# One program instead of two, with block 1's output rows, the sample sums and the second gate behind block 0's rows

### What is the reference?

```python
def ada_params(c, w_ada, b_ada):
    m = jnp.einsum('bd,de->be', jax.nn.silu(c), w_ada) + b_ada
    return jnp.split(m[:, None, :], 6, axis=-1)

def peer_block(xb, w_q, sub_keys, expert_u, expert_v):
    tb = xb.shape[0]
    q = jnp.einsum('td,de->te', xb, w_q).reshape(tb, PEER_HEADS, 2, D_HALF)
    s = jnp.einsum('thpc,hpkc->thpk', q, sub_keys).astype(jnp.float32)
    sv, si = lax.top_k(s, PEER_TOPK)
    ...  # cv, ci: the best 16 of the 256 pair sums of each head; expert = i1 * N_KEYS + i2
    g = jax.nn.softmax(cv, axis=-1).reshape(tb, PEER_HEADS * PEER_TOPK)
    act = jax.nn.gelu(jnp.einsum('tkd,td->tk', expert_u[expert], xb).astype(jnp.float32),
                      approximate=False)
    w = (g * act).astype(xb.dtype)
    return jnp.einsum('tk,tkd->td', w, expert_v[expert])

def layer(x, c, conv_prefix, ...):
    sh1, sc1, gt1, sh2, sc2, gt2 = ada_params(c, w_ada, b_ada)
    h = rms_norm(x, g_pre_mix) * (1 + sc1) + sh1
    p = jnp.einsum('bld,de->ble', h, w_in)
    b_gate, c_gate, hc, u, v = jnp.split(p, ...)
    yc, conv_state = short_conv_mixer(b_gate, c_gate, hc, conv_prefix, conv_w)
    ys, v_rows = chunk_sgu(u, v, sgu_norm_g, w_s, b_s)
    mix = jnp.einsum('ble,ed->bld', jnp.concatenate([yc, ys], axis=-1), w_out)
    x = x + gt1 * rms_norm(mix, g_post_mix)
    h2 = rms_norm(x, g_pre_ffn) * (1 + sc2) + sh2
    x = x + gt2 * rms_norm(peer_ffn(h2, w_q, sub_keys, expert_u, expert_v), g_post_ffn)
    return x, conv_state, v_rows
```

### What does the change do?

The two programs of instructions become one: `begin` and `mix_and_peer` return their engines' parts, and each engine runs one behind the other. Nothing else holds an engine between them than the semaphores that it waits on; the constants of the second part are made at the start. TensorE does block 0's output rows first, then the sample sums, half of the second gate, block 0's first query, the rest of the second gate, the second query, and then block 1's output rows. The second gate's weights, four transfers of 1 MB, go to other buffers. Query weights come in four transfers, each once its space is free. VectorE makes block 1's `x1` rows after its sixth product. The diff, its core (the body of `mix_and_peer`, otherwise the same, moves one level out):

```diff
-        begin(nc, t, scratch, hold, held)
-        mix_and_peer(nc, t, scratch, hold, held, spare)
+        opening = begin(nc, t, scratch, hold, held, ctx)
+        main = mix_and_peer(nc, t, scratch, hold, held, spare, ctx)
+        block = ctx.enter_context(nc.Block())
+        ...
+        @block.gpsimd
+        def _(pool):
+            main["constants"](pool)
+            opening["gpsimd"](pool)
+            main["gpsimd"](pool)
+        ...
+        @block.tensor
+        def _(pe):
+            main["tensor"](pe, opening["tensor"](pe))
 ...
-        FEEDS = MODS * KD // 2
+        FEEDS = (MODS - 1) * KD // 2
 ...
             sp.wait_ge(b_done, CB)
-            sp.wait_ge(projected, 5)
-            for part, cols in enumerate((slice(0, 2 * QCOLS), slice(2 * QCOLS, HEADS * QCOLS))):
-                sp.dma_start(w_q[:, :, cols], ...).then_inc(held["wq_landed"][part], 16)
-            sp.wait_ge(stored, 16 * QUADS * 5)
-            sp.wait_ge(mod_stored, 16 * (QUADS + 1))
 ...
+            sp.wait_ge(v_done, 2)
+            sp.wait_ge(projected, 5)
+            load_queries(0)
+            sp.wait_ge(u_done, G)
+            load_gate2(0)
+            load_gate2(1)
+            sp.wait_ge(c_done, CB)
+            load_queries(1)
+            sp.wait_ge(h_done, CB)
+            load_gate2(2)
+            load_gate2(3)
+            sp.wait_ge(b_done, CB)
+            load_queries(3)
+            sp.wait_ge(ada_done, FEEDS + KD // 2)
+            load_queries(2)
+            sp.wait_ge(ada_added, MODS)
+            ...  # the second gate's rows of mod are stored
 ...
     in begin, TensorE, at its end
-            for k in range(KD):
-                for j in range(QUADS):
-                    cols = w_out[:, k, :].rearrange("p (n j c) -> p n j c", j=QUADS, c=P)[:, :, j, :]
-                    last = pe.matmul(ps_o[Q * j:Q * j + Q, :, :], s_yT[:, k, :], cols, start=(k == 0), stop=(k == KD - 1))
-            last.then_inc(summed, 1)
+            pe.wait_ge(c_copied, CB)
             out_rows_of(0, ps_n, o_done)
-            pe.wait_ge(c_copied, CB)
-            out_rows_of(1, ps_m, o_done)
 ...
     in mix_and_peer, TensorE, at its start
-            turn(0)
             pe.wait_ge(const_done, CONSTS)
-            for hd in range(2):
-                for f, of in head_parts(hd):
-                    f(of)
-            rows_back(0)
+        opening["sample_sums"]()
+        opening["gate2"](0)
+        opening["gate2"](1)
+        opening["total"](1)
+        turn(0)
+        queries(0)
+        opening["total"](2)
+        turn_queries(0)
+        scores(0)
+        opening["gate2"](2)
+        opening["gate2"](3)
+        for f, of in head_parts(1):
+            f(of)
+        rows_back(0)
+        opening["rows_of_1"]()
 ...
     in mix_and_peer, ScalarE
-            std(ps_m[:, :], first, first_std)
+        opening["out_std"]()
+        opening["sums_squared"]()
+        opening["x1_std"]()
+        opening["root"](1)
             turn(0)
+        opening["x1_squared"]()
             keep_head(0)
 ...
                 for found in found_in(n - 1):
                     keep_picked(found)
+            if n == 0:
+                act.wait_ge(out_rows_done, 2)
+                act.wait_ge(stored, 16 * 4 * 5)
+                std(ps_m[:, :], first, first_std)
 ...
     in mix_and_peer, VectorE
-            first_x1()
+        opening["block_x1"]()
...
+        opening["sample_x1"]()
+        opening["sample_h2"]()
             search(0)
-            dve.wait_ge(x1std_done, 2)
-            do(dve.reciprocal(r1[:, 1:2], x1stat[:, 1, 1:2]))
+        opening["gate2_row"]()
             search(1)
 ...
                 for k in range(WIDE):
                     product(WIDE * n + k, ps_x[:, :], dot[:, n % 2, k:k + 1], dots_done)
+                if n == 0 and k == 5:
+                    first_x1()
+                if n == 0 and k == 8:
+                    dve.wait_ge(x1std_done, 2)
+                    do(dve.reciprocal(r1[:, 1:2], x1stat[:, 1, 1:2]))
```

More of the change, by code:

```diff
@@ L139, in begin @@
         mod = sb("mod", [P, 2 * MODS, P])
+        s_x = sb("s_x", [P, PER, P])
+        s_h = sb("s_h", [P, PER, P])
+        s_hT = sb("s_hT", [P, KD, Q])
+        s_y = sb("s_y", [P, PER, P])
+        s_yT = s_hT
+        s_x1 = sb("s_x1", [P, PER, P])
+        s_h2 = s_h
+        stat = sb("s_stat", [P, 3, 3])
+        eps = sb("s_eps", [P, 1])
+        same_row = sb("same_row", [P, QUADS, Q])
+        ostat = sb("f_ostat", [P, 3])
+        x1stat = sb("f_x1stat", [P, 2])
+        c_act = sb("c_act", [P, D])
+        key_rows = [c_rows, c_act]
         gains = sb("gains", [P, 3, PER, P])
@@ L266, in begin, with sync @@
         CONSTS = 9 + 2
-        FEEDS = MODS * KD // 2
-        @block.sync
-        def _(sp):
+        FEEDS = (MODS - 1) * KD // 2
+        def sync(sp):
             def load_ada(n):
@@ L364, in _, with scalar @@
                 pool.dma_start(sample_rows(scratch["h2"], j), s_h2[Q * j:Q * j + NS, :, :]).then_inc(stored, 16)
-        @block.scalar
-        def _(act):
+            pool.wait_ge(stored, 16 * QUADS * 5)
+        def scalar(act):
             own = Steps(act, f_act)
@@ L462, in _, with out_std, sums_squared, x1_std @@
             features(3, 2, 3)
[L463 to L475, removed]
+            def out_std():
+                act.wait_ge(o_done, 1)
+                std(ps_n[:, :], y_junk[:, :], ostat, ostd_done)
+            def sums_squared():
+                act.wait_ge(summed, 1)
+                square(ps_o, s_x1, 1)
+            def x1_std():
+                act.wait_ge(x1_done, 1)
+                std(x_rows[0][:, :], y_junk[:, :], x1stat, x1std_done)
+            def x1_squared():
+                act.wait_ge(row_step, SAMPLE_X1)
+                square(s_x1[:, :, :], s_h2, 2)
+            return {"out_std": out_std, "sums_squared": sums_squared, "x1_std": x1_std, "x1_squared": x1_squared, "root": root,
+                    "own": own}
+        def tensor(pe):
             def ada(n):
@@ L834, in _ @@
             convolved(3)
[L835 to L850, removed]
@@ new lines, in sample_x1 @@
+            def sample_x1():
+                dve.wait_ge(root_done, 2)
+                dve.wait_ge(mod_step, 3)
+                do(dve.reciprocal(stat[:, 1, 2:3], stat[:, 1, 1:2]))
+                do(dve.scalar_tensor_tensor(out=s_x1[:, :, :], in0=ps_o, scalar=stat[:, 1, 2:3], in1=row(GATE1),
+                                            op0=ALU.mult, op1=ALU.mult))
+                do(dve.tensor_tensor(s_x1[:, :, :], s_x1[:, :, :], s_x[:, :, :], ALU.add))
+                assert own.n == SAMPLE_X1
@@ new lines, in sample_h2, with gate2_row @@
+            def sample_h2():
+                dve.wait_ge(root_done, 3)
+                do(dve.reciprocal(stat[:, 2, 2:3], stat[:, 2, 1:2]))
+                do(dve.scalar_tensor_tensor(out=s_h2[:, :, :], in0=s_x1[:, :, :], scalar=stat[:, 2, 2:3], in1=row(SCALE2),
+                                            op0=ALU.mult, op1=ALU.mult))
+                do(dve.tensor_tensor(s_h2[:, :, :], s_h2[:, :, :], row(SHIFT2), ALU.add))
+                assert own.n == SAMPLE_H2
+            def gate2_row():
+                add_bias(GATE2)
@@ L865, in mix_and_peer @@
+            return {"block_x1": block_x1, "sample_x1": sample_x1, "sample_h2": sample_h2, "gate2_row": gate2_row,
+                    "own": pass_own}
+    return {"sync": sync, "gpsimd": gpsimd, "scalar": scalar, "tensor": tensor, "vector": vector}
+def mix_and_peer(nc, t, scratch, hold, held, spare, outer):
     URING = 6
@@ new lines, in sb, with sem @@
+    def sb(name, shape, dt=F32):
+        return outer.enter_context(nc.sbuf_tensor(name, shape, dt))
+    def sem(name):
+        return outer.enter_context(nc.semaphore(name))
+    w_ring = [sb(f"w_ring{i}", [P, KD // 2, 2 * P]) for i in range(2)]
+    dev_z = sb("dev_z", [P, 2 * (2 + PASS)])
+    v_dev = dev_z[:, 0:2 * PASS].rearrange("p (g b c) -> p g b c", g=2, b=2)
+    v_norm = sb("v_norm", [P, 2, 2, P])
+    sq = [v.rearrange("p g b c -> p (g b c)") for v in (v_dev[:, :, :, :], v_norm[:, :, :, :])]
@@ new lines, in mix_and_peer @@
+    c_sb = sb("c_sb", [P, 2, PASS])
+    z = dev_z[:, :].rearrange("p (i n) -> p i n", i=2)
+    shift1_f, scale1_f, gate1_f, shift2_f, scale2_f = [feature[:, n, :] for n in range(5)]
+    u_rows = spare + [sb(f"u_rows{s}", [P, D]) for s in range(URING - 1, len(spare) - 1, -1)][::-1]
+    h2T_main = sb("h2T", [P, KD, P])
+    v_rows = [v_all[:, s * D:(s + 1) * D] for s in range(RING)]
+    q_sb = sb("q_sb", [P, QCOLS])
+    qT_sb = sb("qT_sb", [P, QCOLS])
+    s_sb = sb("s_sb", [P, 2, KEYS])
+    s_less = sb("s_less", [P, 2, KEYS])
@@ new lines, in mix_and_peer @@
+    top_v = sb("top_v", [P, 2, TOPK])
+    top_i = sb("top_i", [P, 2, TOPK], U32)
+    top_f = sb("top_f", [P, 2, TOPK])
+    cand = sb("cand", [P, TOPK, TOPK])
+    cand_less = sb("cand_less", [P, CAND])
+    pair_v = sb("pair_v", [P, TOPK])
```

(255 more changed lines are left out.)

1959 lines of the change are left out of this document (849 added, 1110 removed).

### Where does the old version spend its time?

One profiled execution on the slowest core, in us unless ns is written; L12 is line 12 of the kernel. 1 busy time (PEld: TensorE's weight loads), 2 busy tenths in 40 slices (PEclk: granted clock), 3 DMA queues, 4 the chain that ended last, 5 costly groups with the idle time before them and its releaser, 6 DMA issues.

```text
span 3060.3 us, 28074 instructions
## 1 busy us (share of the span) xinstructions
PE 1807.8 (59%) x9033; PEld 911.2 (30%) x9033; DVE 1957.5 (64%) x5181; ACT 407.9 (13%) x1087; POOL 1980.1 (65%) x2119
## 2 busy tenths in 40 slices
PE   6974767765666766556667654545545545544335
PEld 3743334332233433223334321222222221211001
DVE  1258666656666765666666566677777777777442
ACT  1022010021211101120110210101101111110001
POOL 0036666666666666676666667777777777776775
PEclk9987788876787878678887865676777766667657
DMA  9769999999999999999999999999999999999998
GB/s 338 257 242 378 406 406 406 406 403 413 405 400 405 407 406 399 412 403 407 401 404 400 401 414 408 393 413 413 411 408 399 408 413 410 409 406 391 412 413 337
DMA packets 372131, 1206.14 MB, mean 394 GB/s; under 512 B 38394, under 2 KB 86818, under 8 KB 371987
## 3 DMA queue, kind: packets, MB, share of 16 engines
q0 software_dynamic: 298336, 1083.65, 88.9%
q1 hardware_dynamic: 68610, 117.82, 10.7%
q10 hardware_dynamic: 5040, 2.90, 0.4%
HBM read 1195.46 MB, written 8.76 MB: 393 GB/s over the span
## 4 chain that ended last, share of the span: by engine, by line
DMA 41%; POOL 22%; PE 11%; issue 10%; DVE 9%; ACT 1%; POOLq 0%; ACTq 0%; DVEq 0%
DMA v_all<-in_expert_v_dram,v_idx 22%; DMA wide<-in_expert_u_dram,u_idx 15%; POOL v_all L1263 11%; PE ps_y L2033 8%; POOL wide L1251 7%; DMA u_rows<-in_expert_u_dram,u_idx 5%; POOL u_rows L1251 3%; DVE wide L1732 3%; DVE u_rows L1732 1%; PE ps_a L1975 1%; PE ps_m L1845 1%; DVE pick L1685 1%; DVE pick L1691 0%; DVE pick_f L1696 0%; DVE pair_i L1674 0%
## 5 line engine op out<-in xcount | busy, mean ns | idle before, releaser
L2033 PE MATMUL ps_y<-v_all,spread 128*32 128x512 f32 x4032 | 815.8, 951 | 1055.1 <-DMA v_all<-in_expert_v_dram,v_idx 1042.4
L1263 POOL DMA_INDIRECT v_all<-in_expert_v_dram,v_idx x1008 | 957.5, 950 | 520.4 <-issue 268.6
L1732 DVE CUSTOM_DVE_ANT_0 wide<-wide,ps_x 128x1024 f32<-128x1024 f32 x684 | 826.7, 1219 | 579.8 <-DMA wide<-in_expert_u_dram,u_idx 546.8
L1251 POOL DMA_INDIRECT wide<-in_expert_u_dram,u_idx x684 | 649.5, 950 | 245.5 <-issue 164.4
L2033 PEld LDWEIGHTS ps_y<-v_all,spread 128*32 128x32 f32 x4032 | 160.2, 146 | 1484.3 <-issue 1465.0
L1732 DVE CUSTOM_DVE_ANT_0 u_rows<-u_rows,ps_x 128x1024 f32<-128x1024 f32 x340 | 411.9, 1219 | 278.6 <-DMA u_rows<-in_expert_u_dram,u_idx 263.3
L1251 POOL DMA_INDIRECT u_rows<-in_expert_u_dram,u_idx x340 | 322.2, 948 | 117.0 <-issue 80.8
L1975 PE MATMUL ps_a<-wide,h2T 128*128 128x256 f32 x1024 | 264.9, 416 | 10.0 <-ACT h2T L1379 5.4
L1975 PEld LDWEIGHTS ps_a<-wide,h2T 128*128 128x128 f32 x1024 | 209.3, 211 | 111.6 <-issue 71.4
L1845 PE MATMUL ps_m<-hT,w_ring 128*128 128x256 f32 x768 | 197.3, 414 | 0.0
L1845 PEld LDWEIGHTS ps_m<-hT,w_ring 128*128 128x128 f32 x768 | 158.4, 213 | 49.1 <-issue 26.7
(11 more groups left out here) (322 smaller groups left out, 1837.7 us busy)
## 6 DMA issues: line engine op xcount, KB each, us to landing
w_ring<-in_w_in_dram SPq DMA_DIRECT2D x60, 512.0 KB, 10.5
v_all<-in_w_ada_dram SPq DMA_DIRECT2D x24, 1024.0 KB, 7.6
v_all<-in_expert_v_dram,v_idx POOLq DMA_INDIRECT x1008, 9.6
w_ring<-in_w_out_dram SPq DMA_DIRECT2D x24, 512.0 KB, 10.5
wide<-in_expert_u_dram,u_idx POOLq DMA_INDIRECT x684
wide<-in_w_in_dram SPq DMA_DIRECT2D x5, 2048.0 KB, 21.3
out_rows<-in_x_prompt_dram SPq DMA_DIRECT2D x13, 512.0 KB, 6.8
wide<-in_w_q_dram SPq DMA_DIRECT2D x1, 6144.0 KB, 24.5
```

Source lines behind the costliest of these rows:

```text
L1251: pool.indirect_dma_start(u_rows[g % URING][:, :], None, t["expert_u"][0], bass.IndirectOffsetOnAxis(ap=idx, axis=0)).then_inc(u_landed[g ...
L1263: pool.indirect_dma_start(home[:, :], None, t["expert_v"][0], bass.IndirectOffsetOnAxis(ap=idx, axis=0)).then_inc(landed, 16)
L1732: dve.tensor_tensor_reduce(rows[:, :], rows[:, :], x, 1.0, 0.0, ALU.mult, ALU.add, acc).then_inc(done, 1)
L2033: last = pe.matmul(ps_y[32 * j:32 * j + 32, c * HALF:(c + 1) * HALF], spread[n % 2][:, 32 * m:32 * m + 32], homes[j][0][:, c * HALF:(c + 1 ...
```

### How fast was the old version?

| what | value |
|---|---|
| time, median of 3 (lowest to highest) | 3061.24 us (3061.07 to 3063.64) |
| span of the profiled execution | 3060.3 us |
| busy: TensorE, VectorE, ScalarE, GpSimd | 59%, 64%, 13%, 65% |
| moved by DMA | 1206.14 MB, mean 394 GB/s |
| queue of the gathers | 1083.65 MB, 88.9% of the 16 engines' span |
| chain of waits, by engine | DMA 41%, GpSimd 22%, TensorE 11%, issue 10%, VectorE 9% |

### What did the forecast say?

Behind about 260 us data movement was taken to bound the kernel. An opening about 17 us earlier, less 7 us given back, left 10 us with nothing gained in the body: 3051 us, range 3041 to 3060.

### Faster or slower?

Change in run time: +0.42%.

| | before | after |
|---|---|---|
| time, median of 4 (lowest to highest) | 3062.44 us (3061.07 to 3066.12) | 3075.57 us (3074.09 to 3076.32) |
| ratio to before, 95% interval | | 1.0042 (1.003 to 1.0055) |
| span of the profiled execution | 3060.3 us | 3072.0 us |
| busy: TensorE, VectorE, ScalarE, GpSimd | 59%, 64%, 13%, 65% | 59%, 64%, 13%, 64% |
| gather queue: packets, share of the 16 engines' span | 298336, 88.9% | 298336, 89.3% |

What follows compares the result with a forecast made beforehand.

Steps and rivals of the forecast that it cites:

- the last of the sum: After the opening: the remaining 10 us lead stays, all later time being transfer of the same bytes.
- nothing in the body: Body, expert rows streaming: the change only brings the stream forward and is worth nothing there.
- The bound: Behind about 260 us: data movement bounds the kernel, DMA share 1.03 at 407 GB/s over 400 to 800 us.
- Block 0's rows: Opening: normalised rows there at 169 us, with gate pairs (4.3 us) and sample sums (3.66 us) off their path, together 8 us.
- The first query on TensorE and the first dot product on VectorE: Opening: query near 172 us from 188.86, about 17 us earlier; first product near 196 us from 212.85.
- What is given back: VectorE after six products: some 4 us wait for block 1's rows, 2.5 us more work, gathers stand still; 7 of 17 us.
- The net lead of the opening: What stays of the 17 us earlier start after 7 us are given back: 10 us.
- The strongest way to the other side: Late vector gathers' first indices and later next pass block GpSimd; lead lost and some 4 us more, 3065 us; slower 0.08.

### Why was the prediction wrong?

The time forecast was 3051 us, 10 us below before; measured were 3075.57 us against 3062.44 us, 13 us above.

**The main cause.** The change moved two of the six buffers for rows of the first expert table, `u_rows4` and `u_rows5`, from multiples of 256 bytes to 160 bytes past one. One gather in six lands there. With that, the same 298336 packets of the gathers' queue took 2743 us of each DMA engine instead of 2721 us, the mean 4 KB packet 164.8 ns instead of 163.3, the rate in the body 402 GB/s instead of 407. A body that is bound by these transfers then lost 23 us, bit by bit over 2700 us. Two runs show it from both sides: moving nothing but addresses in the kernel before, those of these two buffers and of the small tensors behind them by 32 bytes, cost 28 us (3088.98 us against 3060.62); putting the two back on multiples of 256 in the changed kernel gave 3047.66 us against 3061.21 for the kernel before, 13.5 us faster. What moved along is not the cause: in both kernels 4 KB packets just ahead of the landings in these two buffers took 160.6 to 161.3 ns with the two on multiples of 256 and 164.0 to 165.1 with them off, and with the small tensors 64 bytes past a multiple, but the 12 other row buffers on one, the kernel before ran at its fastest, 3011.89 us.

**The step that failed** was the last of the sum, which put the change in the body at nothing: "all the later time being transfer of the same bytes", and ahead of it that the change is worth "nothing in the body". In its place the runs showed 23 us more in the body. The bytes were the same, the rate was not. The share of busy queues, 1.03 in both, had been read as a constant cost of the bytes; it says that the queues are full and not how long a packet takes. The full diff shows the cause, five tensors put ahead of the two row buffers, five others put behind and the two buffers allocated in another place, and the prediction priced the order of instructions alone.

**The bound.** That the kernel is bound by its transfers in the body held, and is why a slower packet showed in full: the gathers' queue took 23 us more of each engine, and the body 22.7 us.

**Block 0's rows.** Forecast at 169 us from 177.15 us, for gate products and sample sums taken off TensorE's path; they started at 167.01 us and so ended near 168.

**The first query on TensorE and the first dot product on VectorE.** Forecast 17 us earlier for both; measured 171.44 us from 188.86 (17.4) and 196.26 us from 212.85 (16.6).

**What is given back.** Forecast 7 us of the 17: 4 us of VectorE's waiting for block 1's rows, 2.5 us of its work and the gathers' standstill. This term was sized too large. Measured 3.9 us: the work took 2.7 us, the wait for block 1's rows next to nothing, since two gathers held VectorE 1.1 us and ScalarE's statistics were ready at 205 us and not at 207. The net lead of the opening, forecast at 10 us, was 12.7 us at the 65th product; in the trace of the changed kernel with its buffers on the boundary it was 10.7 us there, and its median is 13.5 us below before.

**The strongest way to the other side** was named as late first indices of the second table and a late next mixing pass, with 3065 us. The sign came, the mechanism did not: the first gather from the second table was issued at 214.34 us where it was at 227.14, and the next pass's first matmuls from the weights' buffer started at 251.3 us where they did at 264.1, both 12.8 us earlier. The 8% given to slower is thus no credit to the reasoning.

**A rule that bears on it.** In the runs the boundary is one of 256 bytes: off it by 32, 64, 160 or 192 bytes the two buffers were slow, and on it fast. The Trainium skill, page "DMA: Bandwidth & Descriptors", section "How a descriptor splits into AXI transactions", states of what a transaction reads that it must start at a multiple of 256 bytes, so that a transfer which starts elsewhere begins at the boundary below, and the bytes ahead of its start cost beats of 32 bytes. Here the buffers are where the gathers write; the boundary agrees with the page, and whether this is the mechanism no run shows. An estimate from that page's count: 4096 bytes from a place 128 past a boundary are 132 beats and not 128, 3.1% more. The mean packet agrees, with 165.0 ns with none of the buffers on the boundary and 159.9 ns with five gathers in six on it, 3.2%. The single packets do not: by the count each one off the boundary would be longer, but 27 in 100 took at most 159 ns with none on it, and 199 in 200 did with five gathers in six on it. By another estimate from the count 32 bytes past should cost less than 160 past (129 and 133 beats); the kernel before with the two 32 past showed a mean of 164.6 ns and the changed kernel with them 160 past 164.8, and a run with them 64 past 164.8 too, so no run here shows such a grading.

### What carries over to other kernels?

When a change adds, drops or reorders tensors ahead of buffers that many transfers fill, compare the buffers' start addresses in the two compiled programs before the traces, and try them at multiples of 256 bytes; with 12 of the 14 row buffers there the kernel before ran 49 us faster. In a kernel bound by transfers, compare packets times duration (share times span) between two runs: equal bytes with a larger product mean slower packets. Whether their order or their addresses make them slow is then settled by a run that moves addresses alone, as here. A lead that melts bit by bit over the body, as here, points at the rate of the transfers and not at a single wait.

### What did the runs show of the hardware?

The duration of a 4 KB gather packet depends on where it lands: 163.2 and 163.3 ns mean with one gather in six on a multiple of 256 bytes, 164.6 to 165.0 with none, 159.9 with five in six. The shares don't add: one sixth brought 28 us (3088.98 to 3060.62), the other five sixths in its place 49 us more (3061.21 to 3011.89), after which 199 in 200 of these packets took at most 159 ns, at 415 GB/s, and those to the two buffers off the boundary must be among them, being one gather in six. In that run the buffers of the mixing weights stood on the boundary too. How far past the boundary a buffer starts made no difference that these runs show (3088.98 us for 32 bytes, 3088.18 us for 64, while 192 in place of 160 left the changed kernel at 3074.33 us).
